# Doubling steps of a triangular inverse on 32x32 tiles of TensorE, in a hybrid attention and RWKV-7 layer

## Chip, cores and metric

One Trainium2 chip, one of its cores. The metric is the device time of one execution in microseconds (us), the median over the runs shown. Durations inside the program come from one profiled execution.

## What is computed

The kernel computes one decoder layer for 256 tokens of width 1024: an RMSNorm, one input projection, eight attention heads and eight RWKV-7 heads of width 64 that read the same projection, a gate on each, one output projection, the residual and a last RMSNorm. All is float32. The part that the change touches is the RWKV-7 recurrence over the tokens:

```python
def step(state, inp):
    r_t, w_t, k_t, v_t, kk_t, a_t = inp
    sa = jnp.einsum('bhvk,bhk->bhv', state, -kk_t)
    state = (state * w_t[:, :, None, :]
             + sa[..., None] * (kk_t * a_t)[:, :, None, :]
             + v_t[..., None] * k_t[:, :, None, :])
    return state, jnp.einsum('bhvk,bhk->bhv', state, r_t)
```

The 256 tokens are cut into 4 chunks of 64. Inside a chunk the removal terms `sa` depend on each other through a strictly triangular 64x64 matrix A of each head, so all `sa` of a chunk follow from one product with the inverse of (I - A). With 8 heads and 4 chunks there are 32 such inverses.

## The kernel before

**Layout.** Two heads share the 128 partitions (head `par` = 0 in partitions 0 to 63, `par` = 1 in 64 to 127). A unit is a pair of heads in one chunk, so there are 16 units, in two halves of 8. `a_neg` holds A (in the memory of `kk`), `u_inv` the inverse that is used at the end (in the memory of `tha`), `t_inv` its transpose (in the memory of `cs`), and `y_sb` an intermediate product Y. The profile names these tiles `kk`, `tha`, `cs` and `y_sb`. Each is 128 partitions by 16 units by 64 columns.

**The inverse.** A is cut into 16x16 blocks on the diagonal. VectorE inverts all 128 diagonal blocks at once by substitution, in another layout (`blk`), and SyncE's queue takes them through DRAM and scatters them onto the diagonals of `t_inv` and `u_inv`, which GpSimd has cleared (L526, L527). Then two doubling steps on TensorE fill in what lies off the diagonal, first from 16 to 32 and then from 32 to 64:

- `Y1`: Y = A times the right columns of `u_inv`; ScalarE copies it from PSUM to `y_sb`, with a row mask (L681).
- `T1` and `U1`: the products that complete the 32-wide blocks of `t_inv` and of `u_inv`; VectorE adds them to what is there (L980).
- `Y2`, ScalarE's masked copy (L547), `U2`, and VectorE's addition (L980): the same from 32 to 64, for `u_inv` alone.

Each product is made by `double` (L1283 to L1291): for 8 units and both heads one float32 matmul with a 64x64 stationary block and 32 moving columns, 16 a half, 32 for both halves. Head 0 works in array rows and columns 0 to 63, head 1 in 64 to 127. The profile shows each of these float32 matmuls as two pairs of LDWEIGHTS and MATMUL. `solve` (`SA`, L1317) is the first to use the finished `u_inv`.

**The order of the work.** It is written by hand in the table `ORDER`. Each engine walks through the whole table and does its own part of each item. A `("w", block, q)` item is one piece of a projection: 24 or 48 matmuls in a float32r split (`w_hi` by ScalarE at L539, `w_lo` by GpSimd at L510 or VectorE at L740; L1082 to L1084 on TensorE). The inverse is threaded between pieces:

```python
("w", "ak", 1), ("Y1", 0), ("Y1", 1),
("w", "ak", 2), ("T1", 0), ("U1", 0), ("T1", 1), ("U1", 1), ("qT", 0), ("qT", 1),
("w", "ak", 3), ("take", "ak"), ("Y2", 0), ("Y2", 1),
("w", "av", 0), ("U2", 0), ("U2", 1), ("R", 0), ("kT", 0), ("kT", 1),
("w", "av", 1), ("SA", 0), ("vT", 1), ("bT", 1), ("S", 0), ("gram", 1),
```

So between a product and the next one that needs its copy, TensorE has a projection piece. On VectorE `take ak` (four float32 operations a token tile, L787 to L791) stands between the additions of `T1`/`U1` and those of `U2`. Eight PSUM banks are shared: 0 to 3 by the projections, 4 to 7 by everything else, in turn; `filled` and `emptied` semaphores guard each.

Of the kernel before, what the change touches and what calls it, by code (L numbers as in the profile page):

```python
# [39 lines left out]
CONST = {}  # L40
_at = 0
for _name, _n in (("ident", P), ("head_mean", P), ("center", P), ("head_sum", P), ("gram_mask", P), ("head_ind", 2),
                  ("row_mask", 3), ("scan", 2 * SEQ), ("causal", 3 * P), ("cos", TT * HEAD),
                  ("sin", TT * HEAD), ("block_eye", BASE * BASE)):
    CONST[_name] = (_at, _at + _n)
    _at += _n
# [121 lines left out]
def hybrid_layer(nc, x, w_blocks, up, const, param, final_gain, a_scratch, t_scratch, out):  # L168
# [6 lines left out]
    with ctx:  # L175
# [65 lines left out]

        xn = [y_sb[:, :, :].rearrange("p u c -> p (u c)"), bk[:, 0:8, :, :].rearrange("p u s c -> p (u s c)")]
        a_neg = kk[:, :, :].rearrange("p a (b c) -> p (a b) c", c=C)
        t_inv = cs[:, :, :].rearrange("p a (b c) -> p (a b) c", c=C)
        u_inv = tha[:, :, :].rearrange("p a (b c) -> p (a b) c", c=C)
        rot = rn[:, :, :].rearrange("p a b -> p (a b)").rearrange("p (t n) -> p t n", t=TT)
        v_att = kp[:, :, :].rearrange("p a b -> p (a b)").rearrange("p (t n) -> p t n", t=TT)
# [159 lines left out]
                eng.wait_ge(st_done, c)  # L407


        def lower16(t):  # L410
            return t.rearrange("p u (b c) -> p u b c", b=2)[:, :, :, 0:BASE]

        def upper16(t):
            return t.rearrange("p u (b c) -> p u b c", b=2)[:, :, :, BASE:2 * BASE]

        def upper32(t):
            return t[:, :, 2 * BASE:C]

        def filled16(bank):
            return bank[:, 0:8 * C // 2].rearrange("p (u b c) -> p u b c", b=2, c=BASE)  # L420

        def filled32(bank):
            return bank[:, 0:8 * C // 2].rearrange("p (u c) -> p u c", c=2 * BASE)

        block = ctx.enter_context(nc.Block())

# [2 lines left out]
        def _(sp):  # L429
# [20 lines left out]
            for item in order_of("sp"):  # L450
                if item[0] == "w" and piece_number(item) + RAW_SLOTS < len(PIECES):
                    load(piece_number(item) + RAW_SLOTS)
                    if item[1] == "wd":
                        sp.dma_start(up_sb[:, :], up).then_inc(s_up, 16)
                        sp.dma_start(cst[:, P:N_CONST], const[:, P:N_CONST]).then_inc(s_const, 16)
                elif item[0] == "a_out":

                    taken(sp, "A", 0)
                    taken(sp, "A", 1)
                    sp.dma_start(a_scratch, a_neg).then_inc(s_a_out, 16)  # L460
                elif item[0] == "gather":
                    sp.wait_ge(s_a_out, 16)
                    for par in range(2):
                        for b in range(C // BASE):
                            u0, row, col = (par * 4 + b) * UNITS, 64 * par + BASE * b, BASE * b
                            sp.dma_start(blk[u0:u0 + UNITS, 0, :].rearrange("u (i j) -> u i j", i=BASE),
                                         a_scratch[row:row + BASE, :, col:col + BASE].rearrange("i u j -> u i j")
                                         ).then_inc(s_gather, 16)
                elif item[0] == "t_out":

                    taken(sp, "neg")
                    sp.dma_start(t_scratch, blk[:, 1:3, :]).then_inc(s_t_out, 16)
                elif item[0] == "scatter":
                    sp.wait_ge(tu_zero, 2)
                    sp.wait_ge(s_t_out, 16)
                    for dst, src in ((t_inv, 0), (u_inv, 1)):
                        for par in range(2):
                            for b in (item[1],):
                                u0, row, col = (par * 4 + b) * UNITS, 64 * par + BASE * b, BASE * b
                                sp.dma_start(dst[row:row + BASE, :, col:col + BASE],  # L480
                                             t_scratch[u0:u0 + UNITS, src, :].rearrange("u (i j) -> i u j", i=BASE)
                                             ).then_inc(s_scatter, 16)
# [48 lines left out]
        def _(act):  # L531
# [36 lines left out]
            def act_part(item):  # L568
# [102 lines left out]
                elif kind in ("Y1", "Y2"):  # L671
                    act.wait_ge(s_const, 16)
                    if kind == "Y2":
                        taken(act, "U1", a[0])
                        copy_out(item, upper32(y_sb[:, 8 * a[0]:8 * a[0] + 8, :]), filled32, scale=cn("row_mask")[:, 2:3])
                    else:
                        act.wait_ge(y_zero, 1)
                        bank = full_bank(act, item)
                        dst = upper16(y_sb[:, 8 * a[0]:8 * a[0] + 8, :])
                        for b in range(2):  # L680
                            ins = A(dst[:, :, b, :], filled16(bank)[:, :, b, :], ACT.Copy, scale=cn("row_mask")[:, b:b + 1])  # L681
                        empty(ins, item)
                elif item in (("take", "ga"), ("take", "gb")):
                    dst = g_a if a[0] == "ga" else g_b
                    if a[0] == "ga":
# [39 lines left out]
        def _(dve):  # L725
# [87 lines left out]
            def dve_part(item):  # L813
# [157 lines left out]
                elif kind in ("T1", "U1", "U2"):  # L971
# [3 lines left out]
                        b, turn = PLACE[("U1", half)]  # L975
                        dve.wait_ge(filled[b], turn + 1)
                    bank = full_bank(dve, item)
                    d = (t_inv if kind == "T1" else u_inv)[:, 8 * half:8 * half + 8, :]
                    d = {"T1": lower16, "U1": upper16, "U2": upper32}[kind](d)
                    empty(V.tensor_tensor(d, (filled32 if kind == "U2" else filled16)(bank), d, ALU.add), item)  # L980
                elif item in (("take", "ga"), ("take", "gb")):

                    dst, n = (g_a, 1) if a[0] == "ga" else (g_b, 3)
# [90 lines left out]
        def _(pe):  # L1074
            mm = nc.tensor.matmul

            def rows(par):
                return slice(64 * par, 64 * par + 64)
# [201 lines left out]
                             start=False, stop=True)  # L1280
                fill(ins, ("PV", p))

            def double(kind, half, lhs, rhs, cols):  # L1283

                bank = free_bank(pe, (kind, half))
                for n in range(8):
                    u = 8 * half + n
                    for par in range(2):
                        ins = mm(bank[rows(par), n * C // 2:(n + 1) * C // 2], lhs[rows(par), u, :],  # L1289
                                 cols(rhs[rows(par), u:u + 1, :]), start=True, stop=True)  # L1290
                fill(ins, (kind, half))  # L1291

            def right_side(c):

# [71 lines left out]
            for item in order_of("pe"):  # L1366
# [32 lines left out]
                    head_out(*args)  # L1399
                elif kind == "Y1":  # L1400
                    pe.wait_ge(s_scatter, 16 * 16)
                    double(kind, *args, a_neg, u_inv, upper16)
                elif kind == "T1":
                    taken(pe, "Y1", args[0])
                    double(kind, *args, y_sb, t_inv, lower16)
                elif kind == "U1":
                    double(kind, *args, t_inv, y_sb, upper16)
                elif kind == "Y2":
                    taken(pe, "U1", args[0])
                    double(kind, *args, a_neg, u_inv, upper32)  # L1410
                elif kind == "U2":
                    taken(pe, "T1", args[0])
                    taken(pe, "Y2", args[0])
                    double(kind, *args, t_inv, y_sb, upper32)
                elif kind == "R":
                    right_side(*args)
                elif kind == "SA":
# [11 lines left out]
def constants():  # L1429
# [19 lines left out]
    put("row_mask", np.concatenate([r // 16 == 0, r // 16 == 2, r < 32], 1))  # L1449
# [47 lines left out]
```

## Time and profile before

| what | value |
|---|---|
| median of 3 runs | 198.92 us (197.93 to 200.4) |
| the profiled execution's own time | 198.07 us |
| its span from first to last instruction | 196.3 us |
| TensorE matmuls busy | 183.9 us (94%), 1748 instructions |
| TensorE weight loads busy | 158.6 us (81%) |
| VectorE busy | 126.2 us (64%) |
| ScalarE busy | 101.9 us (52%) |
| GpSimd busy | 86.7 us (44%) |
| chain that ended last, TensorE's share | 71% |

A MATMUL row's duration runs from its start to its modelled end and overlaps the next one's, so the pace of a run of matmuls is read from their starts: the length of a group, less the duration of one, over the number of steps between starts. In the chain of waits a group's time is from its start to the next piece of the chain.

### The profile page before, as it was taken

What the parts mean: (1) busy time and instruction counts of PE and PEld (TensorE: products, weight loads), DVE (VectorE), ACT (ScalarE), POOL (GpSimd) and SP (SyncE); (2) the same over time, 40 slices, a digit from 0 to 9 for tenths busy, and PEclk for the clock granted to TensorE, in tenths of its full rate; (3) what the DMA queues carried; (4) which work ended last, traced back from release to release, by engine and by line L of the source; (5) the groups of instructions that cost most, each with busy time, mean ns of one, the idle gap of its engine ahead of it and who ended that gap; (6) DMA issues with size and microseconds to landing.
All of it is one profiled execution on the core that took longest, in us unless ns stands there. A gap on an engine that the chain in (4) does not pass through costs nothing.

```text
span 196.3 us, 4374 instructions
## 1 busy us (share of the span) xinstructions
PE 183.9 (94%) x1748; PEld 158.6 (81%) x1748; DVE 126.2 (64%) x268; ACT 101.9 (52%) x191; POOL 86.7 (44%) x49
## 2 busy tenths in 40 slices
PE   7979999999999999999999999999999989999670
PEld 6858999999999987888988877886997967777350
DVE  0694957956936998693155249357246795779882
ACT  4695999944418440338043446562651844732163
POOL 3009823699987631079745134440314224405000
PEclk9999999999999999999999999999999999999998
DMA  6969743546677515795623330603033031700023
GB/s 217 340 225 392 235 150 111 178 145 214 130 166 286 195 61 130 192 286 196 225 99 107 110 109 2 194 25 109 3 107 100 12 110 13 307 0 3 0 89 126
DMA packets 14596, 27.97 MB, mean 142 GB/s; under 512 B 7536, under 2 KB 7664, under 8 KB 14576
## 3 DMA queue, kind: packets, MB, share of 16 engines
q1 hardware_dynamic: 14576, 27.69, 44.2%
q8 instruction: 14, 0.23, 0.5%
q14 instruction: 6, 0.05, 0.1%
HBM read 25.85 MB, written 1.84 MB: 141 GB/s over the span
## 4 chain that ended last, share of the span: by engine, by line
PE 71%; DVE 15%; ACT 5%; DMA 3%; issue 3%; SPq 1%; DVEq 0%; ACTq 0%
PE bank L1082 17%; PE bank L1084 15%; PE bank L1083 15%; PE bank L1289 5%; DVE gn_r L1035 4%; DMA w_raw<-in_wd 3%; PE bank L1247 2%; DVE yc L1038 2%; DVE tmp_a L961 2%; DVE u_lo L821 2%; PE bank L1175 1%; PE bank L1266 1%; DVE kr L1054 1%; PE bank L1317 1%; DVE w_lo L740 1%
## 5 line engine op out<-in xcount | busy, mean ns | idle before, releaser
L510 POOL TENSOR_TENSOR w_lo<-w_raw,w_hi 128x1024 fp32r<-128x1024 f32 x33 | 82.2, 2502 | 93.3 <-ACT w_hi L539 93.3
L539 ACT ACTIVATE w_hi<-w_raw 128x1024 fp32r<-128x1024 f32 x41 | 42.8, 1067 | 26.3 <-DMA w_raw<-in_ak 11.9
L1082 PE MATMUL bank<-u_hi,w_hi 128*128 128x256 f32 x160 | 46.3, 289 | 0.2 <-DVE w_lo L740 0.2
L1084 PE MATMUL bank<-u_lo,w_hi 128*128 128x256 f32 x160 | 45.2, 283 | 0.0
L1083 PE MATMUL bank<-u_hi,w_lo 128*128 128x256 f32 x160 | 45.2, 283 | 0.0
L1082 PEld LDWEIGHTS bank<-u_hi,w_hi 128*128 128x128 f32 x160 | 30.6, 191 | 1.1 <-DVE w_lo L740 0.4
L1083 PEld LDWEIGHTS bank<-u_hi,w_lo 128*128 128x128 f32 x160 | 30.6, 192 | 0.0
L1084 PEld LDWEIGHTS bank<-u_lo,w_hi 128*128 128x128 f32 x160 | 30.6, 191 | 0.0
L1082 PE MATMUL bank<-w_hi,u_hi 128*128 128x512 f32 x48 | 19.6, 409 | 0.0
L1084 PE MATMUL bank<-w_lo,u_hi 128*128 128x512 f32 x48 | 18.8, 391 | 0.0
L1083 PE MATMUL bank<-w_hi,u_lo 128*128 128x512 f32 x48 | 18.8, 391 | 0.0
L1082 PE MATMUL bank<-w_hi,y_hi 128*128 128x512 f32 x32 | 14.4, 451 | 1.8 <-DVE y_lo L1043 1.8
L1084 PE MATMUL bank<-w_lo,y_hi 128*128 128x512 f32 x32 | 12.7, 396 | 0.0
L1083 PE MATMUL bank<-w_hi,y_lo 128*128 128x512 f32 x32 | 12.6, 395 | 0.0
L740 DVE TENSOR_TENSOR w_lo<-w_raw,w_hi 128x1024 fp32r<-128x1024 f32 x8 | 11.4, 1429 | 1.8 <-ACT w_hi L539 1.8
L660 ACT ACTIVATE tmp_a<-tmp_a,amax 128x128 f32<-128x128 f32 (+1 forms) x16 | 7.1, 446 | 7.5 <-DVE amax L953 7.4
L1082 PEld LDWEIGHTS bank<-w_hi,u_hi 128*128 128x128 f32 x48 | 9.0, 188 | 2.0
L1084 PEld LDWEIGHTS bank<-w_lo,u_hi 128*128 128x128 f32 x48 | 9.0, 188 | 2.0
L1083 PEld LDWEIGHTS bank<-w_hi,u_lo 128*128 128x128 f32 x48 | 9.0, 188 | 1.6
L1082 PEld LDWEIGHTS bank<-w_hi,y_hi 128*128 128x128 f32 x32 | 6.0, 188 | 4.8 <-DVE y_lo L1043 2.6
L961 DVE TENSOR_SCALAR tmp_a<-tmp_a,amax 128x128 f32<-128x128 f32 (+1 forms) x16 | 8.9, 598 | 0.3
L1035 DVE RECIPROCAL gn_r<-gn_r 128x256 f32<-128x256 f32 x4 | 7.0, 1748 | 2.2 <-ACT gn_r L697 2.2
(191 smaller groups left out, 318.2 us busy)
## 6 DMA issues: line engine op xcount, KB each, us to landing
w_raw<-in_wo SPq DMA_DIRECT2D x8, 512.0 KB, 3.5
w_raw<-in_k SPq DMA_DIRECT2D x4, 512.0 KB, 7.7
w_raw<-in_r SPq DMA_DIRECT2D x4, 512.0 KB, 4.7
w_raw<-in_v SPq DMA_DIRECT2D x4, 512.0 KB, 4.4
w_raw<-in_ga SPq DMA_DIRECT2D x4, 512.0 KB, 4.3
w_raw<-in_aq SPq DMA_DIRECT2D x4, 512.0 KB, 6.7
w_raw<-in_ak SPq DMA_DIRECT2D x4, 512.0 KB, 5.0
w_raw<-in_av SPq DMA_DIRECT2D x4, 512.0 KB, 5.2
```

Of the source, the lines that this page charges most:

```text
L510: nc.gpsimd.tensor_tensor(w_lo[n % SLOTS][:, :, :], w_raw[n % RAW_SLOTS][:, :, :], w_hi[n % SLOTS][:, :, :].bitcast(f32), ALU.subtract).th ...
L539: A(w_hi[n % SLOTS][:, :, :], w_raw[n % RAW_SLOTS][:, :, :], ACT.Copy).then_inc(hi_done, 1)
L660: A(pr[:, h % 2, lo:hi], pr[:, h % 2, lo:hi], ACT.Exp, scale=HEAD ** -0.5, bias=amax[:, h, 1, t:t + 1], accum_out=amax[:, h, 2, t:t + 1]). ...
L740: V.tensor_tensor(w_lo[n % SLOTS][:, :, :], w_raw[n % RAW_SLOTS][:, :, :], w_hi[n % SLOTS][:, :, :].bitcast(f32), ALU.subtract).then_inc(l ...
L821: ins = V.scalar_tensor_tensor(u_lo[:, k, :], bank[:, i * SEQ:(i + 1) * SEQ], pm("norm_gain", k), u_hi[:, k, :].bitcast(f32), ALU.mult, AL ...
L961: V.tensor_scalar(pr[:, h % 2, lo:hi], pr[:, h % 2, lo:hi], amax[:, h, 0, t:t + 1], None, ALU.mult).then_inc(pr_done, 1)
L1035: V.reciprocal(g, g).then_inc(ginv, 1)
L1038: V.tensor_tensor(y, yz[:, pairs, :], g, ALU.mult).then_inc(gn_step, 1)
L1082: mm(out, a_hi, b_hi, start=first, stop=False, skip_group_check=True)
L1083: mm(out, a_lo, b_hi, start=False, stop=False, skip_group_check=True)
L1084: return mm(out, a_hi, b_lo, start=False, stop=last, skip_group_check=True)
L1289: ins = mm(bank[rows(par), n * C // 2:(n + 1) * C // 2], lhs[rows(par), u, :], cols(rhs[rows(par), u:u + 1, :]), start=True, stop=True)
```

## The change

The same blocks are computed with only the parts of the operands that count. In `Y1`, `T1` and `U1` each head's 64x64 block is cut into its two 32x32 diagonal blocks, and each gets a matmul of its own with a 32x32 stationary block and 16 moving columns: four tiles lie on the diagonal of the array (rows and columns 0, 32, 64, 96), 64 matmuls for both halves in place of 32. In `Y2` and `U2` one 32x32 stationary block and 32 moving columns do for each head: `Y2` reads partitions 32 to 63 (96 to 127) and writes 0 to 31 (64 to 95); two tiles side by side, 32 matmuls as before.

`t_inv` keeps only its 32-wide diagonal blocks, so it is half as wide, and so are its clearing and the addition of `T1`. VectorE adds `U1` in four operations on 32 partitions each, where one on 128 partitions was, and `U2` is two copies on 32 partitions in place of one addition. ScalarE copies `Y1` in one operation a half in place of two, and `Y2` without a mask. Two columns of the mask constant go. The scatter's transfers keep their number and size.

```diff
-        t_inv = cs[:, :, :].rearrange("p a (b c) -> p (a b) c", c=C)
+        t_inv = cs[:, 0:PAIRS // 2, :].rearrange("p a (b c) -> p (a b) c", c=2 * BASE)
...
+        def rows32(par, b):
+            return slice(64 * par + 32 * b, 64 * par + 32 * b + 32)
...
                     if kind == "Y2":
-                        taken(act, "U1", a[0])
-                        copy_out(item, upper32(y_sb[:, 8 * a[0]:8 * a[0] + 8, :]), filled32, scale=cn("row_mask")[:, 2:3])
+                        copy_out(item, y_sb[:, 8 * a[0]:8 * a[0] + 8, 2 * BASE:C], filled32)
                     else:
                         act.wait_ge(y_zero, 1)
-                        bank = full_bank(act, item)
-                        dst = upper16(y_sb[:, 8 * a[0]:8 * a[0] + 8, :])
-                        for b in range(2):
-                            ins = A(dst[:, :, b, :], filled16(bank)[:, :, b, :], ACT.Copy, scale=cn("row_mask")[:, b:b + 1])
-                        empty(ins, item)
+                        copy_out(item, y_sb[:, 8 * a[0]:8 * a[0] + 8, BASE:2 * BASE], filled16, scale=cn("row_mask")[:, 0:1])
...
-                    d = (t_inv if kind == "T1" else u_inv)[:, 8 * half:8 * half + 8, :]
-                    d = {"T1": lower16, "U1": upper16, "U2": upper32}[kind](d)
-                    empty(V.tensor_tensor(d, (filled32 if kind == "U2" else filled16)(bank), d, ALU.add), item)
+                    us = slice(8 * half, 8 * half + 8)
+                    if kind == "T1":
+                        d = t_inv[:, us, 0:BASE]
+                        ins = V.tensor_tensor(d, filled16(bank), d, ALU.add)
+                    elif kind == "U1":
+                        for par in range(2):
+                            for b in range(2):
+                                r = rows32(par, b)
+                                d = u_inv[r, us, 2 * BASE * b + BASE:2 * BASE * b + 2 * BASE]
+                                ins = V.tensor_tensor(d, filled16(bank)[r], d, ALU.add)
+                    else:
+                        for par in range(2):
+                            r = rows32(par, 0)
+                            ins = V.tensor_copy(u_inv[r, us, 2 * BASE:C], filled32(bank)[r])
+                    empty(ins, item)
...
-            def double(kind, half, lhs, rhs, cols):
+            def double16(kind, half, lhs, rhs):
 
                 bank = free_bank(pe, (kind, half))
                 for n in range(8):
                     u = 8 * half + n
                     for par in range(2):
-                        ins = mm(bank[rows(par), n * C // 2:(n + 1) * C // 2], lhs[rows(par), u, :],
-                                 cols(rhs[rows(par), u:u + 1, :]), start=True, stop=True)
+                        for b in range(2):
+                            ins = mm(bank[rows32(par, b), n * BASE:(n + 1) * BASE], lhs(par, b, u), rhs(par, b, u),
+                                     start=True, stop=True)
                 fill(ins, (kind, half))
+
+            def double32(kind, half, lhs, rhs):
+
+                bank = free_bank(pe, (kind, half))
+                for n in range(8):
+                    u = 8 * half + n
+                    for par in range(2):
+                        ins = mm(bank[rows32(par, 0), n * 2 * BASE:(n + 1) * 2 * BASE], lhs(par, u), rhs(par, u),
+                                 start=True, stop=True)
+                fill(ins, (kind, half))
+
+            def a_block(par, b, u):
+                return a_neg[rows32(par, b), u, 2 * BASE * b:2 * BASE * b + 2 * BASE]
...
+            def a_low(par, u):
+                return a_neg[rows32(par, 1), u, 0:2 * BASE]
...
                 elif kind == "Y1":
                     pe.wait_ge(s_scatter, 16 * 16)
-                    double(kind, *args, a_neg, u_inv, upper16)
+                    double16(kind, *args, a_block, u_right)
                 elif kind == "T1":
                     taken(pe, "Y1", args[0])
-                    double(kind, *args, y_sb, t_inv, lower16)
+                    double16(kind, *args, y_block, t_left)
                 elif kind == "U1":
-                    double(kind, *args, t_inv, y_sb, upper16)
+                    double16(kind, *args, t_block, y_right)
                 elif kind == "Y2":
                     taken(pe, "U1", args[0])
-                    double(kind, *args, a_neg, u_inv, upper32)
+                    double32(kind, *args, a_low, u_low)
                 elif kind == "U2":
                     taken(pe, "T1", args[0])
                     taken(pe, "Y2", args[0])
-                    double(kind, *args, t_inv, y_sb, upper32)
+                    double32(kind, *args, t_high, y_high)
```

The place of every item in `ORDER` stays. On TensorE, around `T1` and `U1` (the last matmuls of the piece `ak` 2, the doubling products, and the transposes `qT`), the program before has:

```order
L1082 MATMUL bank<-w_hi,u_hi 128x512
L1083 MATMUL bank<-w_hi,u_lo 128x512
L1084 MATMUL bank<-w_lo,u_hi 128x512
L1289 MATMUL bank<-cs,y_sb 64x32 x16
L1289 MATMUL bank<-y_sb,cs 64x32 x16
L1289 MATMUL bank<-cs,y_sb 64x32 x16
L1289 MATMUL bank<-y_sb,cs 64x32 x16
L1216 MATMUL bank<-cst,rn 128x128 x8
```

and the changed one, in the same place:

```order
L1083 MATMUL bank<-w_hi,u_hi 128x512
L1084 MATMUL bank<-w_hi,u_lo 128x512
L1085 MATMUL bank<-w_lo,u_hi 128x512
L1291 MATMUL bank<-cs,y_sb 32x16 x32
L1291 MATMUL bank<-y_sb,cs 32x16 x32
L1291 MATMUL bank<-cs,y_sb 32x16 x32
L1291 MATMUL bank<-y_sb,cs 32x16 x32
L1217 MATMUL bank<-cst,rn 128x128 x8
```

Nothing moves; there are twice as many matmuls of a quarter of the stationary block and half the columns. On VectorE, from the last operation of `take aq` over `T1`, `U1` to the first of `take ak`, before:

```order
L791 TENSOR_TENSOR rn<-rn,tmp_a 128x512
L980 TENSOR_TENSOR cs<-bank,cs 128x16x16
L980 TENSOR_TENSOR tha<-bank,tha 128x16x16
L980 TENSOR_TENSOR cs<-bank,cs 128x16x16
L980 TENSOR_TENSOR tha<-bank,tha 128x16x16
L787 TENSOR_TENSOR pad_b<-bank,cst 128x512
```

and now:

```order
L780 TENSOR_TENSOR rn<-rn,tmp_a 128x512
L970 TENSOR_TENSOR cs<-bank,cs 128x8x16
L976 TENSOR_TENSOR tha<-bank,tha 32x8x16 x4
L970 TENSOR_TENSOR cs<-bank,cs 128x8x16
L976 TENSOR_TENSOR tha<-bank,tha 32x8x16 x4
L776 TENSOR_TENSOR pad_b<-bank,cst 128x512
```

Four operations have become ten, in the same place between the two rotations.

## Rows read from the trace of the kernel before

**Rows 1.** The page, busy time of each engine, and TensorE's granted clock in 40 slices
```profile
PE 183.9 (94%) x1748; PEld 158.6 (81%) x1748; DVE 126.2 (64%) x268; ACT 101.9 (52%) x191; POOL 86.7 (44%) x49
...
PEclk9999999999999999999999999999999999999998
```

**Rows 2.** Waits of TensorE: line, releaser: us in total, times, longest
```profile
PE bank L1082 <- DVE y_lo L1043: 1.8, 1, 1.8
...
PE bank L1082 <- DVE w_lo L740: 0.2, 1, 0.2
```

**Rows 3.** Chain that ended last, 88 to 112 us: start, us, piece
```profile
89.56 1.99 PE bank L1289 x64
...
94.50 3.85 PE bank L1289 x128
98.35 1.02 PE bank L1216 x8
...
102.14 1.99 PE bank L1289 x64
...
107.08 1.99 PE bank L1289 x64
```

**Rows 4.** Timeline of TensorE, six short windows: start, us, tile, shapes, count
```profile
94.43 0.25 PE L1289 MATMUL bank<-cs,y_sb 64*64 64x32 f32 x2
...
89.92 0.75 PE L1289 MATMUL bank<-tha,kk 64*64 64x32 f32 x20
...
113.55 0.46 PE L1317 MATMUL bank<-r_neg,tha 64*64 64x64 f32 x10
...
77.62 0.84 PE L1247 MATMUL bank<-kr,bk 64*128 64x128 f32 x12
...
36.05 0.69 PE L1185 MATMUL bank<-cst,rn 128*128 128x2 f32 x5
...
109.77 0.71 PE L1216 MATMUL bank<-cst,pad_b 128*128 128x128 f32 x5
```

**Rows 5.** Single matmuls by line: ns minimum/median/maximum, first and last start
```profile
L1289 PE MATMUL bank<-tha,kk x128: 219/219/241, 89.5 to 103.9; 64*64 64x32 f32 x128
...
L1317 PE MATMUL bank<-r_neg,tha x64: 218/218/267, 113.4 to 159.5; 64*64 64x64 f32 x64
...
L1247 PE MATMUL bank<-kr,bk x64: 272/272/373, 77.3 to 149.2; 64*128 64x128 f32 x64
...
L1185 PE MATMUL bank<-cst,rn x16: 165/251/251, 36.0 to 40.6; 128*128 128x2 f32 x16
...
L1216 PE MATMUL bank<-cst,pad_b x8: 272/273/328, 109.6 to 110.4; 128*128 128x128 f32 x8
```

**Rows 6.** Timeline of VectorE, 96 to 117 us: start, us, operation, idle before
```profile
96.53 0.42 DVE L980 TENSOR_TENSOR cs<-bank,cs 128x256 f32<-128x256 f32 x1 [6.70 <-PE bank L1289]
96.87 0.41 DVE L980 TENSOR_TENSOR tha<-bank,tha 128x256 f32<-128x256 f32 x1
...
98.74 0.41 DVE L980 TENSOR_TENSOR tha<-bank,tha 128x256 f32<-128x256 f32 x1
...
116.08 0.29 DVE L948 CUSTOM_DVE_ANT_0 tmp_a<-bank,cst 128x128 f32<-128x128 f32 x1 [1.24 <-PE bank L1259]
```

**Rows 7.** Timeline of GpSimd, 84 to 106 us
```profile
86.88 9.84 POOL L510 TENSOR_TENSOR w_lo<-w_raw,w_hi 128x1024 fp32r<-128x1024 f32 x4 [0.76 <-ACT w_hi L539]
...
105.76 2.46 POOL L510 TENSOR_TENSOR w_lo<-w_raw,w_hi 128x1024 fp32r<-128x1024 f32 x1 [2.31 <-ACT w_hi L539]
```

**Rows 8.** Timeline of VectorE, around the end of TensorE's dense part
```profile
149.54 1.29 DVE L936 TENSOR_TENSOR lr<-bank,cst 128x512 f32<-128x512 f32 x2 [1.33 <-PE bank L1247]
```

**Rows 9.** DMA queues, 80 to 130 us: packets, MB, share of 16 engines
```profile
q8 instruction: 5, 0.08, 0.7%
```

More of the change, by code:

```diff
@@ L42 @@
 for _name, _n in (("ident", P), ("head_mean", P), ("center", P), ("head_sum", P), ("gram_mask", P), ("head_ind", 2),
-                  ("row_mask", 3), ("scan", 2 * SEQ), ("causal", 3 * P), ("cos", TT * HEAD),
+                  ("row_mask", 1), ("scan", 2 * SEQ), ("causal", 3 * P), ("cos", TT * HEAD),
                   ("sin", TT * HEAD), ("block_eye", BASE * BASE)):
@@ L407, in state_ready @@
                 eng.wait_ge(st_done, c)
[L410 to L417, printed above, removed]
+        def rows32(par, b):
+            return slice(64 * par + 32 * b, 64 * par + 32 * b + 32)
         def filled16(bank):
-            return bank[:, 0:8 * C // 2].rearrange("p (u b c) -> p u b c", b=2, c=BASE)
+            return bank[:, 0:8 * BASE].rearrange("p (u c) -> p u c", c=BASE)
         def filled32(bank):
-            return bank[:, 0:8 * C // 2].rearrange("p (u c) -> p u c", c=2 * BASE)
+            return bank[:, 0:8 * 2 * BASE].rearrange("p (u c) -> p u c", c=2 * BASE)
         block = ctx.enter_context(nc.Block())
@@ L478, in _ @@
                             for b in (item[1],):
-                                u0, row, col = (par * 4 + b) * UNITS, 64 * par + BASE * b, BASE * b
+                                u0, row, col = (par * 4 + b) * UNITS, 64 * par + BASE * b, BASE * (b if src else b % 2)
                                 sp.dma_start(dst[row:row + BASE, :, col:col + BASE],
@@ L1288, in double, with u_right, t_block, t_left @@
                     for par in range(2):
-                        ins = mm(bank[rows(par), n * C // 2:(n + 1) * C // 2], lhs[rows(par), u, :],
-                                 cols(rhs[rows(par), u:u + 1, :]), start=True, stop=True)
+                        for b in range(2):
+                            ins = mm(bank[rows32(par, b), n * BASE:(n + 1) * BASE], lhs(par, b, u), rhs(par, b, u),
+                                     start=True, stop=True)
                 fill(ins, (kind, half))
+            def double32(kind, half, lhs, rhs):
[8 more added lines that the diff above has]
+                return a_neg[rows32(par, b), u, 2 * BASE * b:2 * BASE * b + 2 * BASE]
+            def u_right(par, b, u):
+                return u_inv[rows32(par, b), u, 2 * BASE * b + BASE:2 * BASE * b + 2 * BASE]
+            def t_block(par, b, u):
+                return t_inv[rows32(par, b), u, :]
+            def t_left(par, b, u):
+                return t_inv[rows32(par, b), u, 0:BASE]
+            def y_block(par, b, u):
+                return y_sb[rows32(par, b), u, 0:2 * BASE]
+            def y_right(par, b, u):
+                return y_sb[rows32(par, b), u, BASE:2 * BASE]
+            def a_low(par, u):
+                return a_neg[rows32(par, 1), u, 0:2 * BASE]
+            def u_low(par, u):
+                return u_inv[rows32(par, 1), u, 2 * BASE:C]
+            def t_high(par, u):
+                return t_inv[rows32(par, 0), u, :]
+            def y_high(par, u):
+                return y_sb[rows32(par, 0), u, 2 * BASE:C]
             def right_side(c):
@@ L1448, in constants @@
     put("head_ind", i[:, None] // HEAD == np.arange(2)[None, :])
-    put("row_mask", np.concatenate([r // 16 == 0, r // 16 == 2, r < 32], 1))
+    put("row_mask", r % (2 * BASE) < BASE)
     put("scan", (np.arange(2 * SEQ) % C != 0)[None, :])
```

## The prediction

> **What bounds the kernel now.** I read the page first: TensorE's matmuls are busy 94% of the span, and its granted clock is full (2.4 GHz) in all slices but the last [rows 1]. The reader is to see that this is the bound, with one reserve: a busy TensorE may still work far below its peak. Next I asked what TensorE waits for. The longest wait is 1.8 us, for VectorE at the end of the program, and for a weight piece it waited 0.2 us in all [rows 2]. Then the chain that ended last, around the change: it runs through TensorE without a gap, and all four blocks of doubling products lie on it, with 1.99, 3.85, 1.99 and 1.99 us, 9.8 us together, 5% of the span [rows 3]. A microsecond saved there is a microsecond of the chain, as long as nothing that comes later is tied to something else.
>
> **What one matmul costs there.** Five blocks of 64 instructions in 9.8 us are 30 ns each. The question is what makes the 30 ns, since the change has more instructions (512 for 320) of smaller shape. I read the pace from short windows [rows 4], less the duration of one instruction [rows 5]. When a group begins, two of these matmuls are under way within 0.01 us (two in 0.25 us, one alone lasts 0.24): the two heads' tiles run side by side. In the steady part 20 of them take 0.75 us, so the steps between ten pairs are (0.75 - 0.219 - 0.006) / 9 = 58.3 ns. With 64 moving columns in place of 32 a pair still takes (0.46 - 0.218 - 0.006) / 4 = 59 ns (L1317). So the moving columns do not set the pace. With 128 stationary columns a pair takes (0.84 - 0.272 - 0.006) / 5 = 112 ns (L1247), and a single 128-column tile takes 110 ns with 2 moving columns (L1185) and 109 with 128 (L1216). So the pace follows the stationary columns: (112 - 58.3) / 64 = 0.84 ns a column, and a second tile beside the first adds some 2.5 ns to a round (112 for a pair, 109 for one).
>
> The Trainium skill, "TensorEngine Tiling (Array Packing)", Key Properties, says that different tiles load weights and multiply in parallel; the pairs here agree for two tiles, and no row shows four.
>
> **Part 1: Y1, T1, U1 on four tiles.** 64 products for both halves in each of three steps, so 384 instructions, in 96 rounds of four. A round by the rows: 32 stationary columns fewer than now, 58.3 - 32 x 0.84 = 31.4 ns, and two further tiles at 2.5 ns: 36.4 ns. That is 3.49 us.
>
> **Part 2: Y2, U2 on two tiles.** 128 instructions in 64 rounds of two at 31.4 ns: 2.01 us.
>
> **Part 3: the entries.** Each of the four blocks is longer than its rounds by (1.99 - 32 x 0.0583) = 0.12 us; I keep these, 0.48 us.
>
> Sum: 5.98 us where 9.8 stood, so 3.8 us less. The bounds: no cost for the third and fourth tile gives 96 x 31.4 + 64 x 31.4 ns + 0.48 = 5.5 us, 4.3 less. If not even the stationary columns mattered and only the 6 ns between two starts of a pair did, it would be 512 x 0.006 + 0.48 = 3.6 us, 6.2 less. From the other side, the smallest mean distance between starts in the rows is 29.2 ns; if it held for every instruction, 512 x 0.0292 + 0.48 = 15.4 us, 5.6 more. I take 36.4 and 31.4, the values from the nearest rows.
>
> **Part 4: VectorE.** Now a half of T1 and U1 is two operations, 0.75 us from the first's start to the second's end [rows 6]. For a 32-partition operation on 128 elements there is no row; the nearest is 0.29 us on 128 partitions by 128 elements from PSUM, so T1 and four of U1 are at most 1.45 us a half, 0.7 more. The lower bound is no change. TensorE needs them only at Y2, and between lie qT and the piece ak 3 (98.35 to 102.14 [rows 3]), 3.8 us: counted from the start of TensorE's block, half 0 is filled at 1.2 us and in place at 2.7, half 1 at 4.2, and Y2 begins at 2.4 + 3.8 = 6.2 us. VectorE itself had waited 6.7 us before this place [rows 6], so it brings no backlog. U2 becomes two 32-partition copies for one addition of 0.42 us; SA stands behind R, kT and the piece av 1. Cost 0, hidden by the pieces. If that cover went, 0.7 us a half.
>
> **Part 5: ScalarE and GpSimd.** Y1's copies are two instead of four, and behind them TensorE has the piece ak 2; nothing waits. The clearing of `t_inv` is halved in length, some 0.5 us of GpSimd, long before. Cost and gain 0.
>
> **Does the gain reach the end?** TensorE asks for the later pieces 3.8 us sooner. GpSimd has `w_lo` of four pieces (ak 3 to av 2) done by 96.72 us and later waits 2.31 us for ScalarE [rows 7]; the last of the four is used after the first SA at 113.4 us [rows 5], so the supply is some 17 us ahead, and later splits are started by TensorE's own progress. At the end of the dense part VectorE waits for TensorE, 1.33 us [rows 8], and from there the chain goes on through VectorE and ScalarE, each step released by the one before. I see nothing tied to a fixed time, so I take the whole 3.8 us. The profiled execution took 198.07 us (span 196.3 and 1.8 around it), so 194.3; the median of the runs shown is 0.85 above that execution, and half of this I add: 194.6 us.
>
> **The rivals.**
>
> *A floor for each instruction.* Place: the four blocks. Each matmul would need its own 29 ns however small, and 192 more instructions make it slower. For it: the mean distance of starts is 29 ns in all tiled rows, with 32 or 64 moving columns. Against it: the starts are not even but in pairs, two within 0.01 us, and 110 ns belongs to 2 moving columns under 128 stationary ones. Price: +5.6 us, 203.7. It makes the kernel slower from a mean of (9.8 - 0.48) / 512 = 18 ns an instruction on. The Trainium skill, "TensorE: Matmul & The Clock Gate", Back-to-back issue gap, has such a floor, about 25 ns from start to start however few the columns. By it the blocks would be an estimated 12.8 + 0.48 us and the kernel 201.6. The trace disagrees with it for matmuls on different tiles. Chance 0.13.
>
> *Only two tiles side by side.* The hardware, or the order in which the four are issued, gives two at a time in Y1, T1 and U1. For it: no row has four. Against: nothing that I see ties the pairs to two. Each instruction then costs 31.4 / 2 = 15.7 ns: 512 x 0.0157 + 0.48 = 8.5 us, 1.3 less, 196.8 to 197.2 us. Chance 0.13.
>
> *The gain is given back.* TensorE's instructions come by DMA, 16 KB a packet (five in 50 us [rows 9]; 0.7% of 16 engines over 50 us is 1.1 us a packet). T1 and U1 would use 512 in 2.3 us, two packets' worth at twice their duration; a stall of up to 1 us could come. Or VectorE's added operations collide with GpSimd's. Price 1 us: 195.4. Chance 0.14.
>
> **How the numbers follow.** The forecast has 0.60, the rivals 0.13, 0.13 and 0.14. A measurement of this kernel can tell about 2% from no change, here 4.0 us, and the forecast of 3.8 to 4.3 lies on that line: with its doubt I put 0.38 of its 0.60 beyond 2% and 0.22 within; add 0.02 of the third rival. So faster 0.40. Slower: 0.12 from the first rival, whose milder prices are within 2%, and nothing else. Within: 0.48. The range goes down to 192.3, the bound of 6.2 us less, and up to 199.5, which takes in the second and third rivals and leaves out the first.
>
> **What would show it right or wrong.** Right: in the changed profile the doubling blocks take about 1.3, 2.4, 1.1 and 1.1 us, four MATMULs start within some 20 ns, and rounds are 36 ns in Y1 and 31 in Y2. A mean of 9 ns an instruction is right, 16 is the second rival, 25 or more the first. The transposes qT must follow T1 and U1 without a gap, and Y2 must not wait for VectorE. A gap inside T1 and U1 beside an instruction packet is the third rival. If the blocks are short and the end is not earlier, the part on the gain's way to the end is wrong. A clock below full after the small tiles would be a cost that no term has.

## The result and the profile after

The changed kernel took 201.2 us (median of 20 executions, 199.52 to 203.58) where before took 198.85 (197.6 to 200.4). The ratio is 1.013 with a 95% interval of 1.010 to 1.015: slower, by less than 2%. The forecast was 194.6 us with a range from 192.3 to 199.5. Here and below, ratios and their intervals leave out executions more than 1.5% above a kernel's fastest (five of these twenty), while medians and ranges count them.

The profiled execution took 199.52 us, the fastest of its twenty. Against the profiled execution of before (198.07) that is 1.45 us, and this is the loss that the profiles explain; between the medians it is 2.35 us. First the page of the changed kernel, the lines that answer to [rows 1]:

```profile
span 197.7 us, 4764 instructions
...
PE 181.5 (92%) x1940; PEld 155.9 (79%) x1940; DVE 124.2 (63%) x276; ACT 101.3 (51%) x189; POOL 85.2 (43%) x49
...
PE   7889999999999999999499999999999989999670
...
PEclk9999999999999999999759999999999999999998
```

TensorE has a slice in the middle that is half idle, and its granted clock has a dip there. The waits of TensorE in the changed kernel, as in [rows 2]:

```profile
PE bank L1291 <- issue: 2.6, 1, 2.6
PE bank L1083 <- DVE y_lo L1044: 1.8, 1, 1.8
```

The first is new and the longest. "issue" means that nothing in the profile was waited for: no semaphore, no data. The timeline of TensorE shows the place; it is inside the block of T1 and U1 (16x16 parts: L1291; qT: L1217):

```profile
94.00 0.69 PE L1291 MATMUL bank<-cs,y_sb 32*32 32x16 f32 x62
...
94.57 0.72 PE L1291 MATMUL bank<-y_sb,cs 32*32 32x16 f32 x62
95.15 0.70 PE L1291 MATMUL bank<-cs,y_sb 32*32 32x16 f32 x62
98.47 0.23 PE L1291 MATMUL bank<-cs,y_sb 32*32 32x16 f32 x1 [2.62 <-issue]
98.47 0.24 PE L1291 MATMUL bank<-y_sb,cs 32*32 32x16 f32 x3
...
98.55 1.05 PE L1291 MATMUL bank<-y_sb,cs 32*32 32x16 f32 x61
99.53 1.97 PE L1217 MATMUL bank<-cst,rn 128*128 128x128 f32 x8
```

190 of the 256 MATMULs run in 1.85 us, then TensorE stands still for 2.62 us in the middle of a product (four single MATMULs between the first two long rows are left out here), and the rest and qT go at half the pace. The chain of the changed kernel, as in [rows 3]:

```profile
89.86 1.24 PE bank L1291 x105
94.07 1.78 PE bank L1291 x138
95.85 2.62 issue
98.47 1.14 PE bank L1291 x66
99.60 1.90 PE bank L1217 x8
105.31 1.13 PE bank L1301 x64
109.39 1.13 PE bank L1301 x64
...
114.92 0.61 PE bank L1359 x16
```

(The chain's counts leave out MATMULs that ran beside others; the timeline has all.) And the windows of the changed kernel from the start of T1 and U1 to the end of ak 3; the columns are microseconds, busy time of TensorE, its weight loads, VectorE, ScalarE and GpSimd with their counts, the granted clock, the share and rate of the DMA engines:

```profile
94.00:95.85 1.85, 1.85 (x191) 1.75 (x190) 0.49 (x3) 0.00 (x0) 1.85 (x2) 1.00 0.71 226
95.85:98.47 2.62, 0.01 (x2) 0.00 (x1) 0.85 (x3) 0.00 (x0) 1.73 (x1) 0.68 0.63 213
98.47:101.16 2.69, 2.69 (x75) 2.65 (x75) 1.34 (x5) 0.47 (x1) 0.00 (x0) 0.50 0.62 215
101.16:105.24 4.08, 4.08 (x14) 3.01 (x12) 1.23 (x3) 1.67 (x3) 2.08 (x1) 0.70 0.07 25
```

The clock fell from 2.4 to 1.2 GHz during the gap (0.68 on the mean of it) and came back some 5 us after the gap's end. With the starts of [rows 3] the account is:

| stretch | before, us | changed, us | difference |
|---|---|---|---|
| Y1 | 1.99 | 1.24 | -0.75 |
| T1 and U1 | 3.85 | 5.53 (1.78 + gap 2.62 + 1.14) | +1.68 |
| qT and ak 3 | 3.79 | 5.71 | +1.92 |
| Y2, U2 | 1.99, 1.99 | 1.13, 1.13 | -1.72 |
| sum | | | +1.13 |

From the start of Y1 to that of SA it is 23.89 us before (89.56 to 113.45) and 25.06 now (89.86 to 114.92), 1.17 more; 0.3 us of the 1.4 that the span grew lie before Y1. Without the gap and at full clock T1 and U1 would have taken some 2.4 us (1.78 for the first 190, and 66 more at 9.4 ns). So the shape gave 0.75 + 1.45 + 1.72 = 3.9 us, the gap took 2.6 back, and the fallen clock 0.5 in the rest of the block and 1.9 behind it.

What made the gap? In the DMA queues of the changed kernel a packet of instructions was under way in the gap's first part (window 95.8 to 97.2 us), with the columns of [rows 9]:

```profile
q8 instruction: 1, 0.02, 5.5%
```

That is 1.2 us of one engine. TensorE started again 1.4 us after it had landed. **Theory S** (supply): TensorE's instructions come in packets of 16 KB. The changed block runs through one faster than the next is fetched. (Between two bursts stands one projection piece. In `ak` and `av` it is 12 MATMULs of 128x512, 24 instructions with their loads, in 2.9 us; "24 or 48 matmuls" above counts the instructions.) **Rival R**: the stall belongs to the small tiles, to the products of T1 and U1, or to VectorE's operations on 32 partitions, which run beside the gap's start.

### The profile page after: what moved, and what is told of

Same layout as the page of the kernel before. It is cut to its first block, busy times and chain, and to the rows that moved or that the text cites. A ratio compares the mean times of both kernels' runs of the same rounds, so it can differ in the third digit from the quotient of the medians.

```text
span 197.7 us, 4764 instructions
## 1 busy us (share of the span) xinstructions
PE 181.5 (92%) x1940; PEld 155.9 (79%) x1940; DVE 124.2 (63%) x276; ACT 101.3 (51%) x189; POOL 85.2 (43%) x49
## 4 chain that ended last, share of the span: by engine, by line
PE 62%; DVE 15%; ACT 11%; issue 6%; DMA 3%; SPq 1%; DVEq 0%; ACTq 0%
PE bank L1083 14%; PE bank L1084 13%; PE bank L1085 13%; DVE gn_r L1036 4%; DMA w_raw<-in_wd 3%; PE bank L1248 2%; PE bank L1291 2%; ACT w_hi L533 2%; DVE yc L1039 2%; DVE tmp_a L950 2%; DVE u_lo L810 2%; PE bank L1217 1%; PE bank L1267 1%; DVE kr L1055 1%; PE bank L1359 1%
## 5 line engine op out<-in xcount | busy, mean ns | idle before, releaser
L504 POOL TENSOR_TENSOR w_lo<-w_raw,w_hi 128x1024 fp32r<-128x1024 f32 x33 | 81.2, 2475 | 96.2 <-ACT w_hi L533 96.2
L1083 PE MATMUL bank<-w_hi,u_hi 128*128 128x512 f32 x48 | 20.2, 421 | 0.0
L729 DVE TENSOR_TENSOR w_lo<-w_raw,w_hi 128x1024 fp32r<-128x1024 f32 x8 | 10.8, 1345 | 2.1 <-ACT w_hi L533 2.0
```

The source lines that it names most:

```text
L504: nc.gpsimd.tensor_tensor(w_lo[n % SLOTS][:, :, :], w_raw[n % RAW_SLOTS][:, :, :], w_hi[n % SLOTS][:, :, :].bitcast(f32), ALU.subtract).th ...
L729: V.tensor_tensor(w_lo[n % SLOTS][:, :, :], w_raw[n % RAW_SLOTS][:, :, :], w_hi[n % SLOTS][:, :, :].bitcast(f32), ALU.subtract).then_inc(l ...
L1083: mm(out, a_hi, b_hi, start=first, stop=False, skip_group_check=True)
```

## The experiments

**y2u2: Y2 and U2 alone.** The kernel before, with the part of the change that adds no instruction:

```diff
-                    double(kind, *args, a_neg, u_inv, upper32)
+                    double32(kind, *args, a_low, u_low)
...
-                    double(kind, *args, t_inv, y_sb, upper32)
+                    double32(kind, *args, t_high, y_high)
```

with ScalarE's and VectorE's copies of the changed kernel for these two.

> The kernel before, with Y2 and U2 alone on 32x32 tiles (two side by side), so no instruction is added. Theory S (the changed kernel lost its gain because TensorE's instructions arrive too slowly: about 4.1 us from crossing into a new 256-instruction packet until the next one can be used, and then the clock fell to half): no gap inside any doubling block, full clock, Y2 and U2 about 1.15 us instead of 1.98 each, 1.7 us less in all: 197.2 us where before has 198.9, ratio 0.990 to 0.993. Rival R (the stall belongs to the small tiles themselves or to VectorE's 32-partition operations beside them): a gap or a fallen clock in Y2 or U2 too, ratio 1.00 or more.

Measured: 197.45 us, ratio 0.995 (0.992 to 0.998), where 0.990 to 0.993 was expected. The timeline of y2u2 (L1307 is the 32x32 product):

```profile
101.77 1.20 PE L1307 MATMUL bank<-tha,kk 32*32 32x32 f32 x64
105.84 1.20 PE L1307 MATMUL bank<-y_sb,cs 32*32 32x32 f32 x64
...
111.63 0.68 PE L1347 MATMUL bank<-r_neg,tha 64*64 64x64 f32 x16
```

No gap in a doubling block, and both at 1.2 us: the tiles and the 32-partition copies bring no stall here, as S has it. SA starts 1.75 us earlier than before (111.63 against 113.38, 113.4 in [rows 5]), but the span is only 0.7 less. The missing microsecond is near the end, in windows of y2u2:

```profile
181.60:185.60 4.00, 2.17 (x8) 1.40 (x8) 3.42 (x7) 1.14 (x3) 0.00 (x0) 0.88 0.01 2
185.60:189.60 4.00, 4.00 (x14) 3.06 (x12) 2.81 (x7) 2.46 (x6) 0.00 (x0) 0.69 0.29 108
```

and of before, about the same work:

```profile
182.00:186.00 4.00, 2.18 (x9) 1.35 (x9) 3.45 (x6) 0.42 (x1) 0.00 (x0) 1.00 0.00 0
186.00:190.00 4.00, 4.00 (x18) 3.00 (x16) 3.46 (x8) 2.47 (x6) 0.00 (x0) 1.00 0.01 2
```

TensorE is idle for 1.8 us there in both (the wait for `y_lo` of [rows 2]); in one profiled execution its clock fell behind it and in the other it did not. So the full clock that was expected held in the doubling blocks and not near the end.

**shift64: the packets' boundaries moved.** The changed kernel, with 64 instructions more at its start:

```diff
+            for _ in range(16):
+                mm(banks[PROJ_BANKS[-1]][0:32, 0:BASE], r1[0:32, 0, 0:32], r1[0:32, 0, 0:BASE], start=True, stop=True)
```

> The changed kernel with 16 tiny float32 matmuls (64 instructions) more while TensorE waits for the input at the start, so every later instruction lies 64 further on in the packets. Theory S: the gap in the T1 and U1 block comes 64 instructions earlier, after about 158 of its 256 MATMULs instead of 190, and is about as long (2.6 us). Rival R: the gap stays after 190 MATMULs, since nothing near it has changed. Time within 1% of the changed kernel under both.

The timeline of shift64:

```profile
97.05 0.43 PE L1291 MATMUL bank<-cs,y_sb 32*32 32x16 f32 x30
97.75 0.46 PE L1291 MATMUL bank<-cs,y_sb 32*32 32x16 f32 x34 [0.27 <-issue]
98.03 0.74 PE L1291 MATMUL bank<-y_sb,cs 32*32 32x16 f32 x64
98.65 0.43 PE L1291 MATMUL bank<-cs,y_sb 32*32 32x16 f32 x30
101.87 0.66 PE L1291 MATMUL bank<-cs,y_sb 32*32 32x16 f32 x33 [2.79 <-issue]
```

The long gap stands after 30 + 34 + 64 + 30 = 158 MATMULs, the predicted number, 32 earlier than in the changed kernel (64 instructions, a MATMUL and a weight load each). A second, short gap stands 128 MATMULs before it, after 30. So the gaps lie at a fixed place in the stream of instructions, one packet of 256 apart, and not at a place of the computation. R in the form "it belongs to this product or to VectorE" is out. These rows also give one time from packet to packet: at 97.75 TensorE enters a packet that has just come, and at 101.87 it enters the next, 4.1 us later, of which it needed 1.3 to use up the 256 instructions.

The time, 204.16 us in one execution, is 1.5% above the changed kernel and outside "within 1%": Y1 starts 3 us later than in the changed kernel already (92.79 against 89.80). The trace shows where that comes from. Before 37.84 us TensorE waited 1.97 us for ScalarE's `rn` (L630), where it waited 0.33 us in the changed kernel, and from 38.6 to 42.0 us it then ran at half clock. Whether the 64 instructions brought this or the execution was an odd one is not shown.

**not1: fewer instructions in the burst.** The changed kernel without the matmuls of T1 for 7 of 8 units, so most of T1's products are missing:

```diff
-                for n in range(8):
+                for n in range(7 if kind == "T1" else 0, 8):
```

> The changed kernel with 7 of 8 units' matmuls of T1 left out (T1's products are then mostly missing); the block has 288 instructions instead of 512. Theory S: the gap is gone or under 0.5 us, the clock stays full, and the time is 201.2 - 2.6 - 2.4 (clock) - 1.0 (the matmuls left out) = 195.2 us, give or take 1. Rival R (VectorE's operations or the small tiles as such hold TensorE): the gap of 2.6 us stays and the time is 200.2.

Measured once: 195.05 us, where 195.2 was expected. The timeline has the block without a gap, and TensorE's only idle time in it is 0.33 us for VectorE, at qT:

```profile
94.52 0.72 PE L1291 MATMUL bank<-y_sb,cs 32*32 32x16 f32 x63
95.17 0.65 PE L1217 MATMUL bank<-cst,rn 128*128 128x128 f32 x4
96.15 0.63 PE L1217 MATMUL bank<-cst,rn 128*128 128x128 f32 x4 [0.33 <-DVE tha L976]
```

Removing 224 instructions of 1.0 us took about 6 us from the median of the changed kernel and 4.5 from its profiled execution. Over the block the clock was full; near the end, from 183.0 to 186.4 us, it was at half, which the expectation had not foreseen. The block still has small tiles and all of VectorE's ten operations, so neither brings the gap by itself.

**pad256: the same number of instructions in the kernel before.** 64 idle matmuls behind U1 of half 1, all else as before:

```diff
+                if (kind, half) == ("U1", 1):
+                    for n in range(16):
+                        for q in (0, 32, 64, 96):
+                            ins = mm(bank[q:q + 32, 256 + 16 * n:272 + 16 * n], kr[q:q + 32, n, 0, 0:32], kr[q:q + 32, n, 0, 0:16],
+                                     start=True, stop=True)
```

> The kernel before, with 64 idle float32 matmuls on 32x32 tiles (128 MATMULs, 256 instructions) behind U1 of half 1, whose products nobody reads. Their own time is 1.2 us and one change of tile shape 0.1. Theory S: the packet's boundary that lies after about 124 MATMULs of T1 and U1 is followed by the next one 128 MATMULs later, at about the 124th of the idle ones, and there TensorE stands still for 2.5 to 3 us, then the clock falls; T1 and U1 themselves have no gap; 198.3 + 1.3 + 2.8 + about 2 = 204.4 us. Rival R (it comes from the products' own data, from VectorE's operations or from T1 and U1): no gap, 199.6 us.

Measured once: 205.25 us. The timeline of pad256 (L1294 are the idle ones):

```profile
98.18 1.24 PE L1294 MATMUL bank<-kr 32*32 32x16 f32 x126
101.46 0.28 PE L1294 MATMUL bank<-kr 32*32 32x16 f32 x2 [2.04 <-issue]
101.68 0.69 PE L1216 MATMUL bank<-cst,rn 128*128 128x128 f32 x2
```

The gap is there, after 126 of the idle MATMULs (about the 124th was expected), in a kernel whose doubling steps are the old ones. It is 2.0 us long, shorter than the 2.5 to 3 expected, and the whole costs 7 us against before: besides the idle matmuls and the gap, the clock was at half until 107.5 us and again for 3.4 us near the end. T1, U1 and VectorE's operations are here those of before, and not1 and Y1 of the changed kernel (256 instructions on small tiles in 1.31 us) have no gap. With the three together the rival is gone in every form, and S holds.

**spread and spread2: the same matmuls, in smaller bursts.** T1 is needed only by U2, so it can leave the block. spread has this order, and the wait for Y1's copy moves from T1 to U1:

```diff
-    ("w", "ak", 2), ("T1", 0), ("U1", 0), ("T1", 1), ("U1", 1), ("qT", 0), ("qT", 1),
-    ("w", "ak", 3), ("take", "ak"), ("Y2", 0), ("Y2", 1),
-    ("w", "av", 0), ("U2", 0), ("U2", 1), ("R", 0), ("kT", 0), ("kT", 1),
+    ("w", "ak", 2), ("U1", 0), ("U1", 1), ("qT", 0), ("qT", 1),
+    ("w", "ak", 3), ("take", "ak"), ("Y2", 0), ("Y2", 1), ("T1", 0),
+    ("w", "av", 0), ("T1", 1), ("U2", 0), ("R", 0), ("U2", 1), ("kT", 0), ("kT", 1),
```

> The changed kernel with its order changed so that T1 leaves the burst: after ak 2 stand U1 0, U1 1, qT; after ak 3 Y2 0, Y2 1, T1 0; after av 0 T1 1, U2 0, R, U2 1, kT. The same matmuls, but at most 304 instructions between two pieces instead of 528. Theory S: the gap of 2.6 us shrinks to 0 to 0.7 us at any place, the granted clock stays full, and 2.5 to 3.8 us of gain remain: 195 to 196.5 us, ratio 0.982 to 0.989. Rival R: the gap comes with T1 or U1 wherever they stand, or VectorE's additions now stop U2, ratio 1.00 or more.

Measured: 196.69 us, ratio 0.989 (0.986 to 0.993), at the upper edge of the expected ratio. The clock was full around the inverse and fell near the end (184.8 to 188.2 us). The gap of 2.6 us is 0.47 here:

```profile
93.99 0.71 PE L1291 MATMUL bank<-y_sb,cs 32*32 32x16 f32 x62
95.17 0.84 PE L1291 MATMUL bank<-y_sb,cs 32*32 32x16 f32 x66 [0.47 <-issue]
...
105.62 0.69 PE L1301 MATMUL bank<-y_sb,cs 32*32 32x32 f32 x32 [0.56 <-DVE cs L970]
```

The last row is a cost of the new order: VectorE adds T1 of half 0 only after the rotation `take ak`. spread2 mends both on paper:

```diff
-    ("w", "ak", 2), ("U1", 0), ("U1", 1), ("qT", 0), ("qT", 1),
-    ("w", "ak", 3), ("take", "ak"), ("Y2", 0), ("Y2", 1), ("T1", 0),
+    ("w", "ak", 2), ("qT", 0), ("qT", 1), ("U1", 0), ("U1", 1),
+    ("w", "ak", 3), ("T1", 0), ("take", "ak"), ("Y2", 0), ("Y2", 1),
```

> As spread, with two items moved so that both small gaps of spread should close: qT stands ahead of U1 after ak 2 (0.9 us more between two packets of instructions), and T1 0 stands ahead of take ak, so VectorE adds it before the rotation. Theory S (256 instructions of TensorE need some 4.1 us from packet to packet): no gap of more than 0.1 us between the start of Y1 and SA, SA starts 3.6 to 3.9 us earlier than in the kernel before, and since the clock falls for some 2 us near the end in the kernels that get there early, 195 to 196 us, ratio 0.980 to 0.987. Rival (a gap of 0.5 us comes with every burst of 256): the gaps stay and SA starts 2.5 us earlier at most.

Measured: 197.27 us, ratio 0.993 (0.990 to 0.996), no better than spread, and SA starts only 0.5 us earlier than before (112.84): my expectation missed. The two small gaps are gone, but others came, in the timeline of spread2:

```profile
103.37 0.42 PE L1291 MATMUL bank<-cs,y_sb 32*32 32x16 f32 x27
105.33 0.50 PE L1291 MATMUL bank<-cs,y_sb 32*32 32x16 f32 x37 [1.54 <-issue]
...
109.99 0.40 PE L1083 MATMUL bank<-w_hi,u_hi 128*128 128x512 f32 x1 [1.34 <-issue]
```

From the start at 105.33 to that at 109.99, one packet to the next, it is 4.7 us here, and 6.3 us from the packet before (entered at 99.05) to 105.33. I had counted on 4.1 for every packet, and the order left little more. So a burst of small tiles needs more room than its own packet.

**spread2_tail and before_tail: the clock near the end.** In the last token tile the pieces wo 5 and wo 6 are exchanged, so that TensorE has work while it waits for `y_lo`:

```diff
     ("w1", "wo", 4),
-    ("w1", "wo", 6),
     ("w1", "wo", 5),
+    ("w1", "wo", 6),
```

> As spread2, with the pieces wo 5 and wo 6 of the last token tile exchanged, so that TensorE multiplies in the 1.8 us in which it waits for VectorE near the end, and its clock need not fall there. If the fallen clock took back some of the gain: full clock in the last 12 us, and 1 to 2.5 us less than spread2, 193 to 194.5 us. If the end is set by VectorE and ScalarE instead: no difference from spread2 beyond 0.3%.

> The kernel before with only that exchange. Its clock fell near the end in some executions and not in others. If the fallen clock is worth 1 us where it comes: the spread between executions narrows and the median falls by 0.5 to 1.5 us, ratio 0.992 to 0.998. If the end is set by VectorE and ScalarE: ratio 1.00.

Measured: spread2_tail 196.57 us, ratio 0.990 (0.987 to 0.994), which overlaps spread2 and is far from 193 to 194.5; before_tail 198.0 us, ratio 0.998 (0.996 to 1.000). The exchange hardly moves the median, but it removes the upper executions: 12 of before_tail lie from 197.65 to 198.23, the 17 of before beside them from 197.61 to 199.28. Of those 17, the eight with a mean clock of 0.994 or more took 197.61 to 198.17 us, the nine with 0.990 or less 198.18 to 199.28. That suggests that a clock that falls late costs about 1 us, but it does not show it. Of the 23 executions of before that were run beside spread2, four of the thirteen with a mean clock of 0.990 or less took 197.51 to 197.95 us, among the fastest, and eight of before_tail's twelve have such a clock and took no longer than its others. TensorE's wait for `y_lo` in before_tail's profile is 0.42 us instead of 1.82, and the median is almost the same; so what TensorE does in those 1.8 us hardly sets the end.

**y1y2u2: four tiles without the burst.** y2u2, with Y1 on four tiles too (ScalarE copies it from the narrower bank), and T1 and U1 as before:

```diff
-                    double(kind, *args, a_neg, u_inv, upper16)
+                    double16(kind, *args, a_block, u_right)
```

> The kernel before with Y1 on four tiles and Y2 and U2 on two, T1 and U1 as before: 256 instructions in Y1's block, and 256 in T1 and U1's that take 3.8 us. Theory S: no gap anywhere, full clock, Y1 1.3, Y2 and U2 1.15 us, 2.4 us less up to SA; ratio 0.986 to 0.992. A rule of 'four tiles side by side bring a stall' would show one in or after Y1.

Measured: 195.63 us in four executions, ratio 0.988 (0.984 to 0.992), as expected. Y1 has its 256 instructions and no gap:

```profile
88.98 1.31 PE L1309 MATMUL bank<-tha,kk 32*32 32x16 f32 x128
...
110.68 0.68 PE L1365 MATMUL bank<-r_neg,tha 64*64 64x64 f32 x16
```

From the start of Y1 to SA it is 21.7 us, 2.2 less than before (23.9). Four tiles side by side bring no stall here, where a projection piece and the slower T1 and U1 follow.

**y1y2u2_tail: both.**

> y1y2u2 with wo 5 and wo 6 of the last tile exchanged. If both gains are real and apart (2.4 us before SA with no gap of instructions, 1 to 2 us at the end from a clock that stays up and a wait that is filled): 193.8 to 195 us, ratio 0.978 to 0.985, below every kernel so far. If the exchange gives nothing: 195.6 as y1y2u2.

Measured: 195.78 us, ratio 0.986 (0.984 to 0.989). It beats both kernels of this case, by 1.4% against before, but is not to be told from y1y2u2, and misses the 0.978 to 0.985 expected: the exchange at the end gave nothing on top.

**All the gaps side by side.** Counting all of TensorE's records in a trace (loads, MATMULs and its semaphore instructions), every gap shown here with "issue" as its releaser, and one more of 0.75 us in spread2_tail, comes after record 1729, 1985, 2241 or 2497. These numbers are 256 apart, in six kernels with different work at that place. The three middle columns divide the time from TensorE's entry into one packet (by the same count) to its entry into the next, in us:

| kernel | after record | gap, us | entry to the next packet's start | packet under way | landed to TensorE's start | entry to entry | clock in or behind the gap |
|---|---|---|---|---|---|---|---|
| changed | 1985 | 2.62 | 1.3 | 1.2 | 1.4 | 3.9 | half |
| shift64 | 1729 | 0.27 | 2.2 | 0.9 | 1.5 | 4.6 | full |
| shift64 | 1985 | 2.79 | 1.2 | 1.5 | 1.4 | 4.1 | half |
| pad256 | 1985 | 2.04 | 0.2 | 1.7 | 1.6 | 3.5 | half |
| spread | 1729 | 0.47 | 2.2 | 0.9 | 1.6 | 4.7 | full |
| spread2 | 2241 | 1.54 | 3.9 | 1.0 | 1.4 | 6.3 | full |
| spread2 | 2497 | 1.34 | 2.3 | 1.0 | 1.4 | 4.7 | full |
| spread2_tail | 2497 | 0.75 | 1.3 | 1.4 | 1.4 | 4.1 | full |

The last step hardly varies, 1.35 to 1.62 us from the packet's landing to TensorE's next matmul. So the gaps end when a packet has come, which is what theory S says. What varies is when the packet starts.

## Why the prediction was wrong

**The price of a small matmul was right.** Part 1 had 36.4 ns for a round of four. Y1 of the changed kernel is 1.31 us for 128 MATMULs, and (1.31 - 0.178 - 0.02) / 31 = 35.9 ns. Four start within 0.02 us, in its timeline:

```profile
89.80 0.22 PE L1291 MATMUL bank<-tha,kk 32*32 32x16 f32 x4
...
105.42 0.77 PE L1301 MATMUL bank<-tha,kk 32*32 32x32 f32 x38
```

Part 2 had 31.4 ns for a round of two; (0.77 - 0.191 - 0.006) / 18 = 31.8. The sum of 3.8 us was there as 3.9. The rivals "a floor for each instruction" and "only two tiles side by side" are refuted: 9 ns a MATMUL. The Trainium skill, "TensorE: Matmul & The Clock Gate", Measured speedup vs the span model, has some 4 ns of issue overhead for each further tile, and the trace agrees in kind, four starts in 0.02 us. The Trainium skill, "TensorE: Matmul & The Clock Gate", Back-to-back issue gap, has a floor of about 25 ns from start to start, and it does not hold across tiles here: the starts are 9 ns apart on average with four tiles.

**Parts 4 and 5 were right as far as they can be seen.** Y2 did not wait for VectorE, nor T1 for ScalarE. VectorE's five additions of a half took 1.39 us (95.34 to 96.73), where the prediction had at most 1.45.

**The step that failed is "Does the gain reach the end?", and with it the size of the third rival.** The forecast took the whole 3.8 us to the end, so what gets lost on the way stood at nothing. It measured 5.0 us, more than the gain. I looked for anything tied to a fixed time and said I saw nothing; the supply of TensorE's instructions is such a thing, and I had its row [rows 9] in hand. The rival "the gain is given back" had the right mechanism and place at a chance of 0.14, but a price of 1 us. It measured 2.6 us of gap and 2.4 us of fallen clock, in the fastest execution. Two things were wrong in it. I took the packet's 1.1 us on its DMA engine for the time of a fetch; from one packet's entry to the next one's it is 3.5 to 6.3 us in the eight gaps, 3.9 in the changed kernel. And I ended with "a clock below full would be a cost that no term has", while in each of the three gaps of 2 us and more the clock fell to half, in the changed kernel for as much again as the gap. The Trainium skill, "Runtime: NRT & Kernel Launch", Instruction fetch mechanics, says that the sequencer fetches blocks of 256 instructions itself, and that crossing a boundary is mostly hidden. The runs agree with the 256 (gaps 128 MATMULs apart in shift64) and disagree with the rest where small tiles run at 4.6 ns an instruction. At 14.6 ns, the pace of the old 64x64 tiles (58.3 ns for two pairs of a load and a MATMUL), 256 instructions last 3.7 us, and T1 and U1 have no gap in the kernel before, in y1y2u2 and in pad256. One small slip beside this: 194.3 and half of 0.85 is 194.7, not 194.6.

**A second, smaller miss:** a gain ahead of SA does not reach the end whole even without a gap. y2u2 had 1.75 us at SA and 0.7 in its span, and in its profiled execution the clock fell near the end. That the clock took the rest is likely and not shown.

**Left open.** Why a packet starts 0.2 us after TensorE's entry into the one ahead in one case and 3.9 us in another, and whether the weights' DMAs (the engines were 63% busy in the gap of the changed kernel) hold it up, was not tried. Nor is it known what fills the 1.4 us after the landing. Why the median of the changed kernel is 1.7 us above its profiled execution was not seen in a trace; gaps of 2.0 to 2.8 us in different kernels make a varying gap possible.

## What to carry to other kernels

Smaller tiles side by side make each matmul cheap, but they multiply instructions: before splitting, divide the instructions of the burst by 256 and give each packet 5 us, with long matmuls between bursts; in one case of this kernel 6.3 us would have been needed. An idle stretch of TensorE with "issue" as its releaser in the middle of a product, at a distance of 128 MATMULs from another, is the sign of it; a few idle instructions at the start of the program move it and so prove it. And count a stall of TensorE of 2 us or more at more than its length, since in the changed kernel the clock took as much again; behind the shorter stalls here, up to 1.54 us, it stayed full. The part of the change that adds no instruction, or few, was the part worth having.

## What was not expected of the hardware

- TensorE's instruction fetch: 3.5 us (pad256) to 6.3 us (spread2) from the entry into a packet of 256 instructions to the entry into the next, when it has run dry. Of this 1.35 to 1.62 us lie between the packet's landing and TensorE's next matmul.
- A float32 matmul is four instructions in this stream, and a 16-column product on a 32x32 tile costs as many as one on a 64x64 tile.
- The granted clock fell to half in a gap of 2.6 us and was back some 5 us after it. Near the end, behind an idle time of 1.8 us, it fell in the profiled execution of y2u2 and not in that of before. What that costs is not shown; up to about 1 us fits the runs.
